# A two-block kernel on one core: the embeddings' gate takes its first two weight pieces unsplit, and their splits leave the two splitting engines

### Which function is being tuned?

```python
for i in range(2):
    ...                                            # token mixer, layer norm
    f = conv_ffn(x, ffn_w_gate[i], ffn_w_up[i], ..., ffn_w_down[i])
    x = layer_norm(ALPHA * x + f, ln_ffn_g[i], ln_ffn_b[i])
    x = x + jax.nn.sigmoid(x @ ple_w_gate[i]) * (p[i] @ ple_w_proj[i])
```

### What does the change do?

The gate's pieces 1 and 2 are taken raw, as they landed, and each product with them is one float32 matmul on an unsplit copy of the activations (`XSP`, in the place where the high parts of features 0 to 511 lay). Pieces 3 and 4 keep three split products. For features 0 to 511 TensorE waits for ScalarE's copy alone (`"hi"`); VectorE's `second(0, 0)` and `second(1, 0)` are gone. The calls of `cut_until` move: piece 0 ahead of the norm, pieces 3 and 4 after the norm's own work.

```diff
--- before.py
+++ after.py
@@ -491,6 +491,7 @@
         self.PT0, self.LP = f(12232, 1024, 4), f(7880, 256, 4)
         self.POS, self.POSI, self.K1, self.K2 = (f(o, 256) for o in (ARENA - 256, 7880, 19400, 19656))
         self.XS = pair(2048, 8, "XS")
+        self.XSP = f(2048, 1024, 4)
         self.CSK = f(6144, 512, 2)
         self.MX = f(7168, 2048, 8)
         self.SGM = f(7168, 2048, 2)
@@ -727,7 +728,7 @@
             last.then_inc(*up("tr", key, j))
 
     def rows(key, w, X, nk, r0, tile, ready, first, last_, free, among, order, place=None, label=None, hook=None,
-             turns=None):
+             turns=None, plain=None):
 
 
 
@@ -738,13 +739,17 @@
                 P.wait_ge(*at(*(ready(k0 + k, i) if turns else ready(k0 + k))))
                 t, c = slice(128 * i, 128 * i + 128), slice(512 * q, 512 * q + 512)
                 x = tile(k0 + k)
-                last = mm3(bank[among[2 * i + q]][:, :], (X.hi[:, x, t], X.lo[:, x, t]), (h.hi[:, k, c], h.lo[:, k, c]),
-                           first and k0 + k == 0, last_ and k0 + k == nk - 1)
+                ends = first and k0 + k == 0, last_ and k0 + k == nk - 1
+                if h.hi is None:
+                    last = mm(bank[among[2 * i + q]][:, :], plain[:, x, t], h.raw[:, k, c], *ends)
+                else:
+                    last = mm3(bank[among[2 * i + q]][:, :], (X.hi[:, x, t], X.lo[:, x, t]), (h.hi[:, k, c], h.lo[:, k, c]),
+                               *ends)
             return last
 
         tail = max(0, nk - 4) if last_ else nk
         if turns:
-            pieces = [(take(w, r0 + k0, 2, 0, 1024), k0) for k0 in (0, 2)]
+            pieces = [(take(w, r0 + k0, 2, 0, 1024, plain is not None), k0) for k0 in (0, 2)]
             for i in range(2):
                 for h, k0 in pieces:
                     for q in range(2):
@@ -1334,11 +1339,11 @@
         rows(("mx", i), D[("ab_w_out", "c_w_out")[i]], X, n, k0, lambda k: k0 + k, lambda k: X.ready(k0 + k), k0 == 0,
              k0 + n == 8, lambda b, q: ("z", ("ln", i, 0), b, q), banks, BLOCKS, None, ("mxp", i, k0))
 
-    def turn_tokens(key, name, halves, pieces):
+    def turn_tokens(key, name, halves, pieces, read=("lo", "lo")):
 
         ahead[0] = pieces
         for b, j in halves:
-            o = claim(("tr", key, b, j), ("lo", name, b, j), (2 * b + j,))
+            o = claim(("tr", key, b, j), (read[j], name, b, j), (2 * b + j,))
             P.wait_ge(*at("xn", key, b, j))
             for t in range(4):
                 m = 4 * j + t
@@ -1410,12 +1415,13 @@
         ffn(i, Op(X.hi, X.lo, lambda k: ("lo", f"XSl{i}", 1, k // 4)),
             lambda: turn_tokens(("ln", i, 0), f"XSl{i}", ((1, 1),), 0))
         K.mark["ple", i] = taken[0]
-        turn_tokens(("ln", i, 1), f"XSf{i}", ((0, 0), (0, 1)), 1)
+        halves = ("hi", "lo")
+        turn_tokens(("ln", i, 1), f"XSf{i}", ((0, 0), (0, 1)), 1, halves)
         ple_project(i)
-        rows(("pg", i), D["ple_w_gate"][i], X, 8, 0, lambda k: k, lambda k, b: ("lo", f"XSf{i}", b, k // 4), True, True,
+        rows(("pg", i), D["ple_w_gate"][i], X, 8, 0, lambda k: k, lambda k, b: (halves[k // 4], f"XSf{i}", b, k // 4), True, True,
              lambda b, q: ("pga", i, b, q), A4, HALVES, None, None,
              (lambda: turn_features("x3", M.XT, "XC2", (0, 1), (4, 6))) if i == 0 else None,
-             lambda: turn_tokens(("ln", i, 1), f"XSf{i}", ((1, 0), (1, 1)), 0))
+             lambda: turn_tokens(("ln", i, 1), f"XSf{i}", ((1, 0), (1, 1)), 0, halves), M.XSP)
 
     mixed = [Op(M.XS.hi, M.XS.lo, lambda k: ("lo", "XSm0", k if k >= 4 else k // 2)), named(M.XS, "XSm1")]
 
@@ -2459,6 +2465,8 @@
             w(*at("hi", dst, b, j)[:2])
             v.tensor_tensor(M.XS.lo[x], src, M.XS.hi[x].bitcast(F32), ALU.subtract).then_inc(*up("lo", dst, b, j))
 
+        if which:
+            cut_until(K.from_mark(("ple", i), 1))
         sums(0, 0)
         sums(0, 1)
         deviation(0)
@@ -2469,21 +2477,15 @@
         gain(0, 1)
         offset(0, 1)
         sums(1, 1)
-        if which:
-            second(0, 0)
-            second(0, 1)
-            deviation(1)
-            cut_until(K.from_mark(("ple", i), 3))
-        else:
-            deviation(1)
+        deviation(1)
         gain(1, 0)
         root(1)
         offset(1, 0)
         if which:
             gain(1, 1)
             offset(1, 1)
-            cut_until(K.from_mark(("ple", i), 4))
-            second(1, 0)
+            second(0, 1)
+            cut_until(K.from_mark(("ple", i), 5))
         else:
             gain(1, 1)
             second(0, 0)
@@ -3112,13 +3114,15 @@
         def first(b, j):
             w(*at("tr", key, b, j))
             src = M.bank[K.bank("tr", key, b, j)][:, :].rearrange("p (j t) -> p j t", j=4)
-            a.activation(M.XS.hi[:, 4 * j:4 * j + 4, 128 * b:128 * b + 128], src, ACT.Copy).then_inc(*up("hi", dst, b, j))
-
+            X = M.XSP if which and j == 0 else M.XS.hi
+            a.activation(X[:, 4 * j:4 * j + 4, 128 * b:128 * b + 128], src, ACT.Copy).then_inc(*up("hi", dst, b, j))
+
+        if which:
+            cut_until(K.from_mark(("ple", i), 1))
         root(0)
         first(0, 0)
         if which:
             first(0, 1)
-            cut_until(K.from_mark(("ple", i), 3))
             root(1)
             cut_until(K.from_mark(("ple", i), 4))
             first(1, 0)
```

### What does the profiler show before the change?

How to read it: one execution, slowest core, us unless ns; L and a number is a source line. 1 busy time by engine, 2 the same in 40 slices (tenths; PEclk the granted TensorE clock), 3 DMA queues, 4 the chain that set the end, 5 groups by cost and what they waited for, 6 DMA issues and landing times.

```text
span 1568.3 us, 23688 instructions
## 1 busy us (share of the span) xinstructions
PE 1481.0 (94%) x10132; PEld 1116.7 (71%) x10132; DVE 817.5 (52%) x1188; ACT 662.9 (42%) x897; POOL 9.2 (1%) x19
## 2 busy tenths in 40 slices
PE   6799999999999999999999888999989988999997
PEld 2486868789997433332387657999968866999986
DVE  4456465364675201100165667655676586655665
ACT  4443335534443322223243654544444363545433
POOL 0000000000000000000000000000000000000000
PEclk9899999999999999999999899999999999999999
DMA  9436301333753999999962225455444323454540
GB/s 346 162 108 214 122 28 58 107 108 115 267 200 125 351 386 386 386 386 387 387 210 81 96 76 184 166 209 187 168 161 164 133 81 134 172 205 162 198 151 27
DMA packets 142064, 297.69 MB, mean 190 GB/s; under 512 B 6711, under 2 KB 18280, under 8 KB 141000
## 3 DMA queue, kind: packets, MB, share of 16 engines
q1 hardware_dynamic: 140064, 287.95, 52.1%
q0 software_dynamic: 1136, 5.66, 1.0%
q10 hardware_dynamic: 760, 2.58, 0.5%
HBM read 295.11 MB, written 1.05 MB: 189 GB/s over the span
## 4 chain that ended last, share of the span: by engine, by line
PE 79%; DVE 10%; ACT 5%; DMA 3%; SPq 2%; issue 1%; ACTq 0%; DVEq 0%
PE bank L539 77%; DVE cut L1596 3%; SPq L3233 2%; PE bank L552 2%; ACT cut L2608 2%; DVE stat L1832 1%; DMA ring<-in_moe_w_up 1%; DMA ring<-in_moe_w_gate 1%; ACT arena L2818 1%; DMA ring<-in_moe_w_down 1%; DVE stat L2433 0%; DVE XT L2453 0%; DVE XT L2447 0%; DVE XT L2430 0%; DMA arena<-in_hy 0%
## 5 line engine op out<-in xcount | busy, mean ns | idle before, releaser
L539 PE MATMUL bank<-pairs,cut 128*128 128x256 f32 (+1 forms) x4712 | 584.1, 284 | 8.7 <-DVE pairs L2460 3.0
L539 PEld LDWEIGHTS bank<-pairs,cut 128*128 128x128 f32 (+1 forms) x4712 | 572.1, 191 | 19.4 <-issue 15.8
L1596 DVE TENSOR_TENSOR cut<-raw,cut 128x2048 fp32r<-128x2048 f32 (+2 forms) x152 | 342.5, 2264 | 246.8 <-ACT cut L2608 246.5
L2608 ACT ACTIVATE cut<-raw 128x2048 fp32r<-128x2048 f32 (+2 forms) x152 | 285.3, 1888 | 155.9 <-PE bank L539 136.4
L539 PE MATMUL bank<-cut,pairs 128*128 128x512 f32 (+1 forms) x1404 | 330.6, 393 | 17.5 <-DVE cut L1596 14.3
L539 PEld LDWEIGHTS bank<-cut,pairs 128*128 128x128 f32 x1404 | 257.0, 189 | 83.2 <-DVE cut L1596 16.1
L539 PE MATMUL bank<-ring,arena 128*32 128x512 f32 (+1 forms) x2304 | 252.0, 593 | 2.0 <-DMA ring<-in_moe_w_up 1.3
L539 PE MATMUL bank<-arena 128*128 128x128 f32 (+10 forms) x748 | 185.0, 405 | 24.2 <-ACT arena L2658 7.4
L539 PEld LDWEIGHTS bank<-ring,arena 128*32 128x32 f32 x2304 | 73.6, 110 | 171.6 <-issue 160.6
L539 PEld LDWEIGHTS bank<-arena 128*128 128x128 f32 (+4 forms) x748 | 109.1, 192 | 80.1 <-issue 42.1
L2625 ACT ACTIVATE ring<-ring 128x1024 f32 x48 | 50.7, 1057 | 182.6 <-DMA ring<-in_moe_w_up 65.0
(11 more groups left out here) (295 smaller groups left out, 865.9 us busy)
## 6 DMA issues: line engine op xcount, KB each, us to landing
ring<-in_moe_w_gate SPq DMA_DIRECT2D x64, 512.0 KB, 10.8
ring<-in_moe_w_up SPq DMA_DIRECT2D x64, 512.0 KB, 11.3
ring<-in_moe_w_down SPq DMA_DIRECT2D x64, 512.0 KB, 10.4
raw<-in_w_in SPq DMA_DIRECT2D x30, 1024.0 KB, 5.3
raw<-in_ffn_w_gate SPq DMA_DIRECT2D x22, 1024.0 KB, 5.0
raw<-in_ffn_w_up SPq DMA_DIRECT2D x22, 1024.0 KB, 5.1
raw<-in_ffn_w_down SPq DMA_DIRECT2D x22, 1024.0 KB, 5.2
raw<-in_w_mod SPq DMA_DIRECT2D x18, 1024.0 KB, 5.1
```

The costliest lines, as they stand in the source:

```text
L539: return pe.matmul(o, l, r, start=start, stop=stop, skip_group_check=True)
L1596: v.tensor_tensor(lo, M.raw_of(K, i, n), hi.bitcast(F32), ALU.subtract).then_inc(*up("lo_w", i))
L2608: a.activation(M.cut_of(K, i, n)[0], M.raw_of(K, i, n), ACT.Copy).then_inc(*up("hi_w", i))
```

### How long did it take before?

| what | value |
| --- | --- |
| time, median of 3 | 1571.0 us (1570.44 to 1572.6) |
| the profiled execution | 1570.07 us, span 1568.3 us |
| TensorE busy | 1481.0 us (94%) |
| VectorE, ScalarE busy | 817.5 us (52%), 662.9 us (42%) |
| chain that ended last | PE 79%, DVE 10%, ACT 5%, DMA 3% |
| first layer's gate, 1160 to 1186 us: idle time of TensorE ahead of pieces 1 and 2, of their second half, of pieces 3 and 4 | 1.53, 0.98, 1.68 us |

### What was predicted before the run?

TensorE was taken to set the time where the change acts; waits removed, less dearer unsplit matmuls, gave 2 x 1.85 = 3.7 us off, so 1567.3 us, range 1564.8 to 1569.8 us.

### Did it help?

The kernel now needs 0.57% more time.

The changed kernel took 1579.23 us (median of 13 runs, 1574.54 to 1589.54) against 1571.18 us for the kernel before in 13 runs beside it. The ratio is 1.0057 with a 95% interval of 1.0038 to 1.0077, so by the ratio the change costs about 9 us (6 to 12); the two medians lie 8.05 us apart.

A forecast was written before the change was run, and what follows sets the result against it.

The forecast's parts named there:

- The step that failed: Between token halves 0 and 1 in each layer: VectorE's 0.70 us goes, so the step shrinks from 1.85 to 1.1 us.
- the wait between the two halves: TensorE's 0.98 us wait in each layer for the second token half's activations, one of three short waits on the path.
- VectorE's 0.70 us: VectorE's share at the second token half's activations, forecast to go; ScalarE's 0.61 us stays, partly under transposes.
- the step to half 1: From half 0 to half 1, second layer: shrinks from 1.85 to 1.1 us, half 1 running 1543.5 to 1550.5 us.
- The rest of the sum: Splitting waits of 1.52 and 1.68 us go, unsplit tiles cost more; 1.85 us gained in each of two layers.
- a half's eight unsplit matmuls: TensorE on pieces 1 and 2: 0.86 us each, so eight tiles go from 5.85 to about 6.9 or 7.0 us.
- The waits of 1.52 and 1.68 us for splits: TensorE's waits in each layer for the split of pieces 1 and 2 and of piece 4; both should go.
- the prediction had 1.85: Pieces 3 and 4 start about 1.85 us earlier in the second layer; the first should gain the same.
- The way to the other side that was named: Unsplit pieces stay in landing buffers, next mixer's weights land late; a 5 us first-layer wait would give 1572.3 us.

### Why was the prediction wrong?

The forecast was 1567.3 us (1564.8 to 1569.8), 3.7 us faster, with a chance of 0.06 for slower by over 0.2%. Measured were 1579.23 us, a ratio of 1.0057.

**The main cause.** The change made the kernel slower by about 9 us because it put VectorE's subtraction `second(1, 1)`, which makes the low part of features 512 to 1023 of token half 1 (the second 128 tokens), behind the split of weight piece 4, the gate's last. That subtraction frees the PSUM bank which the gate's output tile (1, 1), half 1's second 512 columns, takes over, so TensorE stood still in the profiled execution for 3.23 us in each of the two layers, in the middle of half 1. With that one subtraction put back ahead of the split, and everything else of the change kept, the wait was gone in both layers and the kernel took 1565.64 us, a ratio of 0.9966 (0.9944 to 0.9989) to the kernel before, where the change as made had 1.0057. With it put back in the first layer alone the kernel took 1573.29 us, and the wait stood in the second layer only. With VectorE's order left as changed, but ScalarE's part of piece 4's split made earlier, so that VectorE's part no longer had to wait, it took 1565.06 us.

**The step that failed.** Of the wait between the two halves, the prediction took VectorE's 0.70 us off: the step to half 1 "shrinks from 1.85 to 1.1 us, so half 1 starts at 1543.5 and ends at 1550.5 us". The start was right: half 1 began 1.12 us after the end of half 0. The run to the end was not: TensorE waited for VectorE after all, for 3.23 us, one tile later. The prediction looked at which data half 1 reads, found only ScalarE's copy of features 0 to 511, and struck VectorE off the list. It did not ask which bank each tile writes and who frees it. Two of half 1's banks still held transposes, and one of these is freed only by VectorE's subtraction of features 512 to 1023. The code showed both before the run: the bank's release is the `read[j]` in `turn_tokens`, and the split of piece 4, `cut_until` up to 5 in the diff, became the call just ahead of `second(1, 1)` in VectorE's program (that call itself stands outside the diff's lines).

**The rest of the sum held.** The prediction put a half's eight unsplit matmuls at 6.9 to 7.0 us in place of 5.85; they took 7.03 us. The waits of 1.52 and 1.68 us for splits went, as forecast. With the subtraction put back, the stretch from the projection's first matmul to pieces 3 and 4 was 20.42 us against 22.60 in the second layer, 2.18 us shorter. Of that, 0.32 us come off, by which the run of matmuls on pieces 3 and 4 shows longer when no wait stands ahead of it (11.76 against 11.44). This leaves 1.86 us a layer; the prediction had 1.85. The time of that kernel is 5.3 us below the kernel before (1.7 to 8.8), and the forecast of 3.7 us lies in that interval.

**What the wait added up to.** In the profiled execution a layer lost 3.23 us in the wait, 0.27 us by starting a run of matmuls anew, and 1.69 us by a lower clock behind it (twelve records took 7.11 us, and 5.42 us behind the same wait in the kernel with the subtraction put back in the first layer alone, where the clock stayed up). Less the 1.86 us gained, that is 3.33 us a layer and 6.7 us in all. Of the 9.1 us between the two profiled spans, 1.5 more is a slow stretch in the second layer's last matmuls of the feed-forward part, ahead of the gate (TensorE in the timeline, before and then changed):

```profile
1517.23 11.44 PE L539 MATMUL bank<-cut,pairs 128*128 128x512 f32 x48 [2.22 <-DVE cut L1596]
1521.55 12.93 PE L540 MATMUL bank<-cut,pairs 128*128 128x512 f32 x48 [2.22 <-DVE cut L1602]
```

Such a slow stretch came in executions of kernels with and without the 3.23 us wait. The last microsecond was there ahead of the first layer's gate, in a part that the change does not edit. The same 48 matmuls of the first layer start at 1142.59 us in the profiled execution before and at 1143.83 us in the changed one; in the other three kernels they start at 1138.61 to 1140.22 us, so single executions differ there by up to 5 us, and why was not traced.

**Open.** Without the clock, the wait would leave the change at 2 x (3.23 + 0.27 - 1.86) = 3.3 us slower, below the interval of the measurement (6 to 12 us); with it, at 6.7 us, inside. So the lower clock probably came in many executions, which is argued and not shown. The mean granted clock of the timed executions points the same way: 0.9758 with both waits, 0.9777 with one, 0.9792 and 0.9798 with none, and 0.9785 in the kernel before. How often it came behind a given wait was not counted. By the ratios, the wait costs about 7 us a layer (1.0057, 1.0011 and 0.9966 with two, one and none), and the trace shows 5.2 us with the lower clock and 3.5 us without; the intervals are too wide to tell whether something else adds to it.

**The way to the other side that was named** did not happen. The prediction feared that pieces held longer in the landing buffers would make the next mixer's weights late by 5 us. In the first layer TensorE ran from the gate into that mixer's first matmuls with no idle time, in the changed kernel and also with the subtraction put back, where it came there earlier.

### What carries over to other kernels?

When a change takes an engine out of a product's inputs, list for each output tile also the buffer that it takes over and the instruction that frees it; a tile can wait for an engine whose data it never reads. The Trainium skill's page "PSUM — Partial Sum Buffer" (section "Specifications (TRN2)") gives eight banks in each partition, of 512 float32 values each. By this kernel's program all eight were in use at that point (two for half 0's results, two for the transposes, four for the projection), so every new tile had to inherit one; the wait of 3.23 us agrees with that. In a program that runs in order, put the short instruction that frees something ahead of the long one that may itself have to wait, and check at the moved line what now stands before the lines that stayed.

### What did the runs show of the hardware that was not expected?

An unsplit float32 matmul of 128x128 by 512 columns shows as two records of 0.43 us each, 0.86 us, against 0.73 us for three fp32r products of the same shape: for this shape splitting is the faster form on TensorE, and leaving it out pays only in waits and in work of the other two engines.

A wait of TensorE was followed by the lower clock in some executions and not in others. Behind the wait of 3.23 us the clock fell in two of three profiled cases (twelve records took 7.11 us twice and 5.42 us once), and behind the wait of 2.1 to 2.2 us ahead of the feed-forward part's last 48 matmuls in three of ten (11.44 us where it stayed up, 12.9 to 13.0 us where it fell). The Trainium skill's page "TensorE: Matmul & The Clock Gate" (section "Part 1: The HAM clock gate") has two levels, 1.2 and 2.4 GHz. The weight loads behind the wait of 3.23 us, 0.85 us apart in the slow part and 0.43 us apart around it, agree with two levels a factor of two apart.

The clock of a whole execution goes with its time in the kernel with the subtraction put back: from 1558.73 us at a mean granted clock of 0.984 to 1571.52 us at 0.974. In the kernel before the link is looser; one execution took 1576.45 us at 0.985.
